# Low halves of the value units moved from GpSimd to VectorE, with a new order of gate sums and loads

**Profile.** How to read it: one execution, slowest core, us unless ns; L and a number is a source line. 1 busy time by engine, 2 the same in 40 slices (tenths; PEclk the granted TensorE clock), 3 DMA queues, 4 the chain that set the end, 5 groups by cost and what they waited for, 6 DMA issues and landing times.

```text
span 166.9 us, 2572 instructions; the slowest of 8 cores (163.5 to 166.9 us)
## 1 busy us (share of the span) xinstructions
PE 156.6 (94%) x978; PEld 119.7 (72%) x978; DVE 113.8 (68%) x218; ACT 73.9 (44%) x119; POOL 29.2 (18%) x35
## 2 busy tenths in 40 slices
PE   7999897999999999999899899999999999999960
PEld 5788885888888887785485668687788686688640
DVE  2447789999999860159989929989999225831052
ACT  3565435554566327695412239581202330674020
POOL 6500010000000105000005252338005310000001
PEclk9999999999999999999999999999999999999996
DMA  3899999999999993797673999972998187400001
GB/s 93 224 341 235 337 331 339 340 326 329 362 327 311 328 317 132 216 293 249 202 298 135 287 287 284 346 307 73 288 300 345 30 308 294 119 6 4 4 0 63
DMA packets 10253, 39.26 MB, mean 235 GB/s; under 512 B 1153, under 2 KB 1153, under 8 KB 9346
## 3 DMA queue, kind: packets, MB, share of 16 engines
q1 hardware_dynamic: 10242, 39.10, 72.1%
HBM read 38.83 MB, written 0.26 MB: 234 GB/s over the span
## 4 chain that ended last, share of the span: by engine, by line
PE 59%; issue 18%; DMA 10%; SPq 3%; POOL 3%; DVE 2%; ACT 2%; POOLq 0%; DVEq 0%; ACTq 0%
PE bank L1039 20%; PE bank L982 20%; DMA mod_in<-mod_t 10%; PE bank L1015 6%; POOL w_lo L400 3%; PE bank L1056 3%; PE bank L990 3%; SPq L333 2%; DVE mod_in L634 1%; PE bank L1109 1%; PE bank L1071 1%; ACT w_hi L420 1%; PE bank L1092 1%; PE bank L1125 1%; PE bank L1023 1%
## 5 line engine op out<-in xcount | busy, mean ns | idle before, releaser
L400 POOL TENSOR_TENSOR w_lo<-raw,w_hi 128x1024 fp32r<-128x1024 f32 x8 | 20.2, 2534 | 55.5 <-ACT w_hi L420 55.5
L1039 PE MATMUL bank<-w_lo,h_hi 128*128 128x512 f32 x64 | 25.6, 401 | 0.8 <-POOL w_lo L400 0.8
L420 ACT ACTIVATE w_hi<-raw 128x1024 fp32r<-128x1024 f32 x16 | 17.0, 1060 | 18.4 <-DMA raw<-w_units 14.9
L1039 PE MATMUL bank<-w_hi,h_hi 128*128 128x512 f32 x64 | 25.0, 390 | 0.0
L1039 PE MATMUL bank<-w_hi,h_lo 128*128 128x512 f32 x64 | 25.0, 390 | 0.0
L634 DVE CUSTOM_DVE_ANT_0 mod_in<-mod_in,c_act,x_all 128x1024 f32<-128x1024 f32 x16 | 19.9, 1276 | 0.8 <-DMA mod_in<-mod_t 0.8
L1015 PE MATMUL bank<-raw,h_own 128*64 128x256 f32 x160 | 18.4, 382 | 0.0
L1015 PEld LDWEIGHTS bank<-raw,h_own 128*64 128x64 f32 x160 | 11.1, 137 | 6.8 <-issue 1.8
L1039 PEld LDWEIGHTS bank<-w_lo,h_hi 128*128 128x128 f32 x64 | 12.0, 188 | 5.2 <-issue 1.6
L982 PE MATMUL bank<-h_hi,w_hi 128*128 128x512 f32 x56 | 14.1, 393 | 1.3 <-ACT h_hi L450 1.3
L1039 PEld LDWEIGHTS bank<-w_hi,h_hi 128*128 128x128 f32 x64 | 12.0, 188 | 2.6
(11 more groups left out here) (144 smaller groups left out, 232.2 us busy)
## 6 DMA issues: line engine op xcount, KB each, us to landing
raw<-w_units SPq DMA_DIRECT2D x44, 512.0 KB, 8.8
mod_in<-mod_t SPq DMA_DIRECT2D x7, 1024.0 KB, 16.4
raw<-gate_t SPq DMA_DIRECT2D x8, 512.0 KB, 7.7
x_all<-x_in SPq DMA_DIRECT2D x2, 512.0 KB, 8.1
mod_in<-mod_t SPq DMA_DIRECT2D x2, 512.0 KB, 11.0
x_all<-x_in SPq DMA_DIRECT2D x1, 544.0 KB, 5.4
x_all<-x_in SPq DMA_DIRECT2D x2, 256.0 KB, 9.1
raw<-w_units SPq DMA_DIRECT2D x2, 256.0 KB, 13.4
```

What stands on the lines that cost most here:

```text
L400: g.tensor_tensor(lo_of(w), raw_of("w", w), hi_of(w).bitcast(F32), ALU.subtract).then_inc(s_wlp, 1)
L420: a.activation(hi_of(w), raw_of("w", w), ACT.Copy).then_inc(s_whi, 1)
L1039: ins = t_.matmul(bank[j][:, :], h[:, kk, j * P:(j + 1) * P], src[:, k * SEQ:(k + 1) * SEQ], start=(kk == 0 and n == 0), stop=(kk == KC - ...
```

**Timings so far.**

| | before |
|---|---|
| median of 3 runs | 172.49 us (169.86 to 173.65) |
| the profiled execution's own time | 168.81 us |
| its span, slowest core | 166.9 us (the cores: 163.5 to 166.9) |
| mean granted TensorE clock of that core | 0.990 |
| TensorE busy | 156.6 us, 94% |
| VectorE busy | 113.8 us, 68% |
| ScalarE busy | 73.9 us, 44% |
| GpSimd busy | 29.2 us, 18% |
| low half by GpSimd, 8 times | 2.53 us each |
| low half by VectorE, 9 times | 1.22 us each |
| gate sum by VectorE, 8 times | 1.29 us each |

**Computes.**

```python
c_act = silu(c)
shift, scale, gate = split(c_act @ w_mod + b_mod, 3)
h = rmsnorm(x, norm_gain) * (1 + scale) + shift
q_a, k_a, v_a, f_logit, g_a, q_b, k_b, v_b, q_i, k_i, w_i, g_b = split(h @ w_in)
# 8 heads of forgetting attention: causal softmax with cumulated log-sigmoid(f) as bias
y_a = fox_attention(q_a, k_a, v_a, log_sigmoid(f_logit + b_forget)) * silu(g_a)
# 8 heads that attend to the 128 keys with the best index score of each query, with ALiBi
y_b = dsa_attention(q_b, k_b, v_b, q_i, k_i, w_i) * silu(g_b)
x = x + gate * (concat([y_a, y_b]) @ w_out)
return rmsnorm(x, final_gain)          # x is 512 x 1024, float32
```

**Modification.** VectorE makes the low halves of all 17 split units; GpSimd makes none, and its semaphore goes. VectorE's list gets the eight new low halves, and in it most gate sums stand later. The gate units stand later in the ring too. The adds of the squares become a tree whose last three adds follow the last three squares one by one. The broadcasts of the inverse root and of the gate are written as transposes instead of matmuls with the identity.

```diff
-BY_VECTOR = list(range(KC)) + [W_NO["v0", 1]]
-BY_POOL = [w for w in SPLIT if w not in BY_VECTOR]
+BY_VECTOR = list(SPLIT)
...
-GATE_BEHIND = {W_NO["v0", 1]: [0, 1, 2], W_NO["qb", 3]: [3], W_NO["v0", 2]: [4], W_NO["v0", 3]: [5], W_NO["v1", 0]: [6],
-               W_NO["ga", 3]: [7]}
+GATE_BEHIND = {W_NO["v0", 1]: [0], W_NO["v0", 2]: [1, 2], W_NO["v0", 3]: [3, 4], W_NO["v1", 0]: [5], W_NO["ga", 3]: [6],
+               W_NO["v1", 1]: [7]}
...
-            for w in BY_POOL:
-                split_lo(w)
...
-            for n, (into, other) in enumerate(((0, 1), (2, 3), (0, 2), (4, 5), (6, 7), (4, 6))):
-                dve.wait_ge(s_sq, (2, 4, 4, 6, 8, 8)[n])
-                if n in (2, 5):
+            for n, (into, other) in enumerate(((0, 1), (2, 3), (0, 2), (4, 5), (4, 6), (4, 7))):
+                dve.wait_ge(s_sq, (2, 4, 4, 6, 7, 8)[n])
+                if n in (2, 4, 5):
...
+            split_lo(W_NO["v0", 0])
             selector()
             key_ramp()
             mask_front()
             forget_in()
             weight_columns()
+            split_lo(W_NO["v0", 1])
             gate_sum(0)
-            split_lo(W_NO["v0", 1])
-            gate_sum(1)
-            forget()
             accumulate(0)
             accumulate(1)
-            gate_sum(2)
+            forget()
             accumulate(2)
             accumulate(3)
             score_rows()
             topk_round(0)
             topk_round(1)
-            gate_sum(3)
+            split_lo(W_NO["v0", 2])
             for n in range(3):
                 forget_mask(n)
             topk_round(2)
+            gate_sum(1)
+            gate_sum(2)
+            split_lo(W_NO["v0", 3])
+            forget_mask(3)
             topk_round(3)
-            gate_sum(4)
-            forget_mask(3)
             mask_logits(0)
             mask_logits(1)
             invert(0)
             invert(1)
+            split_lo(W_NO["v1", 0])
             topk_round(4)
+            gate_sum(3)
             topk_round(5)
-            gate_sum(5)
+            gate_sum(4)
             mask_logits(2)
             mask_logits(3)
             invert(2)
             invert(3)
-            gate_sum(6)
+            split_lo(W_NO["k7", 0])
+            gate_sum(5)
             topk_round(6)
             topk_round(7)
             topk_round(8)
-            gate_sum(7)
-            widen_gate()
+            split_lo(W_NO["v1", 1])
+            gate_sum(6)
             topk_round(9)
             topk_round(10)
             topk_round(11)
             topk_round(12)
             topk_round(13)
+            split_lo(W_NO["v1", 2])
             topk_round(14)
             topk_round(15)
+            gate_sum(7)
+            widen_gate()
             selected()
+            split_lo(W_NO["v1", 3])
             gate_mul(0)
             for n in range(QT):
                 slope_mask(n)
...
-                    ins = t_.matmul(bank[G_BANK][:, q * P:(q + 1) * P], gate_w[:, q, :, :].rearrange("p a i -> p (a i)"),
-                                    ident[:, :], start=True, stop=True)
+                    ins = t_.transpose(bank[G_BANK][:, q * P:(q + 1) * P], gate_w[:, q, :, :].rearrange("p a i -> p (a i)"),
+                                       ident[:, :])
```

More of the change, by code:

```diff
@@ L222, in build @@
         s_whi = sem("weights_hi")
-        s_wlp = sem("weights_lo_by_gpsimd")
         s_wlv = sem("weights_lo_by_vector")
@@ L306, in split @@
         def split(eng, w):
[L308 to L311, removed]
+            eng.wait_ge(s_wlv, BY_VECTOR.index(w) + 1)
         def hi_of(w):
@@ L396, in _ @@
             g.memset(bias_f[:, :].bitcast(F32), 0.0).then_inc(s_cst, 1)
-            def split_lo(w):
-                pool.wait_ge(s_whi, SPLIT_NO[w] + 1)
-                g.tensor_tensor(lo_of(w), raw_of("w", w), hi_of(w).bitcast(F32), ALU.subtract).then_inc(s_wlp, 1)
             for k in range(KC):
@@ L952, in _ @@
             for j in range(QT):
-                ins = t_.matmul(bank[R_BANK][:, j * P:(j + 1) * P], rstd[:, j:j + 1].broadcast_to([P, P]),
-                                ident[:, :], start=True, stop=True)
+                ins = t_.transpose(bank[R_BANK][:, j * P:(j + 1) * P], rstd[:, j:j + 1].broadcast_to([P, P]), ident[:, :])
             ins.then_inc(s_r, 1)
```

**Effect.** New time over old: 0.9902, so faster.

The changed kernel takes 168.07 us (median of 10 runs, 167.41 to 171.66), the kernel before 169.74 us (10 runs, the earlier three among them; 168.79 to 173.65). The ratio is 0.9902, 95% interval 0.9874 to 0.993: faster by 1.0%, or 1.7 us. Ratios and their intervals leave disturbed runs out.

The account below looks back on a forecast made before the run. From 62 us on the prediction took TensorE to bound the kernel. Its terms, -1.3 + 1.2 - 0.3 = -0.4 us on 172.49, gave a forecast of 172.0 us, with a range of 169.7 to 174.0 us.

Parts of the forecast that it names:

- Two holes of TensorE close: TensorE's waits at 80.13 us and 92.7 us, 0.55 and 0.8 us long, were both to close: -1.3 us.
- 0.55 us before the second index products: TensorE's hole at 80.13 us, where the second pair of index products waits for the first accumulation; forecast to close.
- 0.8 us before the third value unit: TensorE's hole at 92.7 us, where a value unit waits for GpSimd's low half of 3.23 us; forecast to close.
- VectorE's new load gives 1.2 us back at the last logits: VectorE's added low halves and gate sums delay the second gate product, so TensorE waits at the last logits: +1.2 us.
- the selection of the 128 keys: VectorE's top-k selection, ahead of the first gate product, was to end near 135.5 us instead of 129.9.
- The forecast's own times: Second gate product forecast to end near 141.6 us; the last logits, which need it, began at about 141.8 before.
- The gate's broadcast as transposes: The gate's broadcast, 1.06 us, was to halve when written as transposes, of which perhaps 0.3 us counts.
- The shorter adds of the squares give nothing: At the start, the shorter tree of squares lies ahead of a wait for the modulation weights and gives nothing.
- The level: The time of the kernel before, 172.49 us, from which the forecast of 172.0 us was summed.

**Why the prediction was right in direction and wrong in size.**

The main cause of the 1.0% is the new order, the ring of loads and the places in VectorE's list together. With that order alone, and all eight low halves still on GpSimd, the kernel took 166.33 us, a ratio of 0.9891 to the kernel before. Moving the low halves to VectorE, which gives the change its name, brought no time: in the old order it made the kernel slower (ratio 1.0074), and on top of the new order the ratio was 0.9939 instead of 0.9891 (their intervals overlap) while each core's stretch from its first own projection to the last matmul grew from 95.6 to 96.1 us.

- **Two holes of TensorE close, -1.3 us: right in the holes, half right in the reason.** The forecast took 0.55 us before the second index products and 0.8 us before the third value unit from the slowest core. Both are gone on all cores. The mean stretch was 96.9 us before and is 95.6 us with the new order alone, 1.3 us less. That the mean gives the forecast's number is in part luck: it also holds a hole of 1.67 us on another core that the forecast didn't have, and the core that the sum was made on gained 1.5 us. The forecast named GpSimd's slow low half (3.23 us) as the price and VectorE's 1.2 us as the remedy, with the earlier loads beside it. The new order does it alone: the earlier load let ScalarE begin the high half 2.7 to 4.9 us earlier, GpSimd's low half then took 2.53 us, and it ended 3.3 us before the reader came. With the new list in the old ring, that low half took 2.4 us, with no gate sum ahead of it, and the hole stood on three cores instead of seven; the kernel as a whole gained nothing (ratio 0.9995).
- **VectorE's new load gives 1.2 us back at the last logits: the mechanism right, the size off.** This is the step of the sum that failed. The wait is there, for the second gate product, as forecast, but it measured 0.25 us on seven cores and 0.90 us on one. From the start of the last logits to the start of the value unit behind them it is 2.45 us in the mean instead of 1.88, so 0.57 us were given back, half of what the sum had: 0.49 us on seven cores and 1.12 us on one. Counted from the start of a core's own projections, the forecast had the selection of the 128 keys end at 70.1 us (135.5 on the core it used). It ended at 69.2 us on seven cores and at 69.8 us on one. A gain of 0.55 us was left out: the first step of the selection fell from 0.96 to 0.41 us once no low half of GpSimd ran beside it. The other 0.4 us on the seven cores were not traced to one step. The one core lost 0.63 us to a late load of the last key unit. The forecast's own times (141.6 us against 141.8 - 1.3) give 1.1 us rather than the 1.2 us in its sum.
- **The gate's broadcast as transposes, -0.3 us: too much.** It fell from 1.06 to 0.60 us, but the value products behind it then waited 0.35 us for ScalarE's last copy of the values (it ended at 148.66 us on the slowest core, and they started at 148.75), and so started 0.04 us earlier.
- **The shorter adds of the squares give nothing: not contradicted.** With these adds and the transposes alone the ratio was 1.0022 (0.9966 to 1.0077); a few tenths of a microsecond can't be told from that.
- **One core stood for eight.** The metric is the slowest core, and the sum was made on the one that was slowest in one profile. Its stretch was 97.1 us; two others had 97.9 and 97.5 us. Core 0 lost 1.67 us at the first logits, since two gate sums of VectorE ran beside GpSimd's low halves and took 2.77 and 2.47 us instead of 1.27. Which core gets which hole changes from run to run: with only the shorter adds and the transposes put in, that wait (1.44 us) stood on core 6. After the change seven cores take 96.1 us and one 96.7, so the worst of eight gained 1.2 us and the mean 0.8.
- **The level, wrong by 2.75 us.** The forecast of 172.0 us started from 172.49 us, a median of three. Over ten runs the kernel before takes 169.74 us. This alone put the measured 168.07 us below the range of 169.7 to 174.0 us: the same ratio from 172.49 us would be 170.8 us.

Corrected, the sum is -1.3 + 0.57 - 0.04, some -0.8 us in the mean of the cores. Measured were 1.7 us (1.2 to 2.1 by the interval). The part from 0.8 to 1.2 may be the larger gain of the worst core, since the metric takes the slowest; what lies above 1.2 us is not settled by any run.

That the gate sum is stretched can be read as a block. On core 0 before, GpSimd's low half ended at 86.28 + 2.37 = 88.65 us, and the gate sum that began at 86.96 ended 1.08 us after that; the second pair there gives 1.08 us again. The Trainium skill, "SBUF — State Buffer", section "Who interferes with whom", says that a VectorE instruction with two SBUF inputs contends with a GpSimd instruction that reads SBUF. The trace agrees. For VectorE's 2-port modes the same section says that whoever issues first keeps the shared ports and the other fully blocks; these two gate sums look like that, within 0.2 us of their 1.27. On other cores it was GpSimd's low half that was stretched, to 3.57 us on core 1 and 3.87 us on core 2, although its record began 0.07 and 0.38 us before the gate sum's. So the record that starts first is not always the one that goes first; the last section has the limit between the two cases.

**What to carry to other kernels.**

When an engine waits for a slow step, look first at when that step could have begun: here the load of its input was late and another engine's work stood beside it, and the new order of loads and steps closed the hole with the slow engine left as it was. In a ring of buffers the order of loads and the order in which the units are used are one thing: the new list without the new ring gave nothing (ratio 0.9995), and with VectorE's low halves added it cost 4.6%. The new ring without the new list was not run. For a metric that takes the slowest of several cores, read the holes of all cores before making a sum, since the same wait was 0 on one and 1.67 us on another.

**What was not expected of the hardware.**

- VectorE and GpSimd stretch each other. Gate sums of 1.27 us took up to 2.83 us (in the run with the new list in the old ring), and low halves of 2.4 us up to 4.05 us (in the run with only the adds and transposes). In the traces of all eight cores of the four kernels in which GpSimd makes low halves, the starts decide which of the two it is. Where the gate sum began at most 0.56 us after the low half, or before it, the low half was the stretched one and ended 2.2 to 2.3 us after the gate sum. Where it began 0.64 us or more after, the gate sum was the stretched one and ended about 1.1 us after the low half. Each time the stretched one ends as if it had run alone, nearly whole, behind the other. The top-k steps, with one large input, kept their 0.67 to 0.69 us beside it.
- The compare step of the selection (64 x 512) took 0.96 us beside a low half of GpSimd, and 0.41 us without one. With the new order alone it took 2.57 us on one core, where it began 0.2 us after a low half of 2.51 us and ended 0.27 us after it.
- Four matmuls with the identity, 128 x 128 in float32, are eight records and 1.06 us; as transposes they are four records and 0.60 us.
